# A hybrid decoder layer on eight cores: the first stage without its barrier, with x, small tables and first weights issued in another order

### Which function is being tuned?

```python
def mixer_layer(x, c, buf_a, buf_b, s0, ada_w, ada_b, norm_pre, w_in, ...):
    mod = jax.nn.silu(c) @ ada_w + ada_b              # D_MODEL = 1024
    shift, scale, gate = jnp.split(mod, 3, axis=-1)
    h = rmsnorm(x, norm_pre) * (1.0 + scale[:, None]) + shift[:, None]
    proj = h @ w_in                                   # 1024 -> 10256
    # A: short gated convolution;  B: gated delta rule, 8 heads, chunked scan
    ...
    merged = jax.nn.sigmoid(gA) * yA + jax.nn.sigmoid(gB) * yB
    y = x + gate[:, None] * rmsnorm(merged @ w_o, norm_post)
    return y, new_buf_a, new_buf_b, S
```

### What was edited?

The first stage becomes four functions that are called at the head of the second block, so the block's end with its barrier is gone. SyncE issues x without waiting for modulation weights, the tables hvb, tri and sels behind it; vecs and tiles 1, 3, 5 and 7 of x are issued on ScalarE's queue. GpSimd issues the four parts of wA right behind the four modulation weights, then w_head, w_ab and the masks. Tiles 4 to 7 of x and c have other places in the arena; tiles 4 to 7 lie where ring buffers of the scan come later, so that wA's place is free. The turns of n >= 8 use four banks, not six. The first projections wait for their tokens, and the planner gets landing times for these loads.

```diff
 def projs():
-                    first = f_tokens(nb) if u == 1 else [("F", 0, "lh1")] if u == 2 else []
+                    first = f_tokens(nb) if u == 1 else [("F", 0, "lh1")] if u == 2 else [("F", nb, "in")] if u == 0 else []
+                    if u == 0:
+                        first.append(("F", 0, "wh"))
...
 def branch_a():
-                        yield st("pe", k(f"pa{j}", nb), 0.9, *load, *(f_tokens(nb) if v == 1 else []), reader=k(ev, nb))
+                        yield st("pe", k(f"pa{j}", nb), 0.9, *load, *(f_tokens(nb) if v == 1 else [("F", nb, "in"), ("F", j, "wA")] if v == 0 else []), reader=k(ev, nb))
...
     def f_squares():
+        for nb in range(2):
+            yield st("dma", ("F", nb, "in"), 0.5 + 3.2 * nb)
+        for j, us in ((0, 0.5), (1, 2.0), (3, 3.5), (2, 5.0)):
+            yield st("dma", ("F", j, "wA"), us)
+        yield st("dma", ("F", 0, "wh"), 9.0)
...
     def f_rates():
-        yield st("dma", ("F", 0, "wab"), 4.0)
+        yield st("dma", ("F", 0, "wab"), 10.0)
...
-        fx = [arena_t[:, i * D:(i + 1) * D] for i in range(8)] + ...
+        fx = [arena_t[:, (zr0_off if i >= 4 else 0) + i % 4 * D:(zr0_off if i >= 4 else 0) + (i % 4 + 1) * D] for i in range(8)] + ...
...
-        c17 = arena_t[:, zr0_off:zr0_off + D]
+        c17 = fx[16]
...
         def turn_bank(n):
-            return B[n % ROT] if n < 16 else B[2 + n % 4]
+            return B[n % ROT] if n < 8 else B[2 + n % 4]
...
+        def first_sync(sp):
+            sp.dma_start(out=c17[0:1, :], in_=cp_d).then_inc(s_c, 16)
+            sp.dma_start(out=c17[1:17, :], in_=cs).then_inc(s_c, 16)
+            sp.dma_start(out=ident[:], in_=ident_d).then_inc(s_id, 16)
+            for i in (0, 2, 4, 6, *range(8, NT)):
+                if i == 16:
+                    sp.wait_ge(p_ct, 1)
+                sp.dma_start(out=fx[i] if i < 16 else fx[i][0:NS, :], in_=...).then_inc(s_x[i], 16)
+            sp.dma_start(out=hvb[:], in_=hvb_d).then_inc(s_hv, 16)
+            sp.dma_start(out=tri, in_=tri_d).then_inc(s_tri, 16)
+            sp.dma_start(out=sels, in_=sels_d).then_inc(s_tri, 16)
+
+        def first_gpsimd(g):
+            for i in range(4):
+                g.dma_start(out=ada[i], in_=wt3(ada_w[i])).then_inc(s_ada[i], 16)
...
+            for j in (0, 1, 3, 2):
+                g.dma_start(out=wA[:, j], in_=wt3(w_bra[0, j])).then_inc(s_wA[j], 16)
+            g.dma_start(out=wts[0][:], in_=wt3(w_head[0])).then_inc(s_w[0], 16)
+            g.dma_start(out=wab, in_=wt3(w_ab)).then_inc(s_wg, 16)
+            g.dma_start(out=maskb[:], in_=maskb_d).then_inc(s_mk, 16)
+            g.dma_start(out=sel24[:], in_=sel24_d).then_inc(s_mk, 16)
+            g.dma_start(out=mkb[:].rearrange("p t l n -> p (t l n)"), in_=mks_d).then_inc(s_mk, 16)
+            for i in (3, 7):
+                scale_x(g, i, i // 2)
+
+        def first_scalar(act, tables):
+            act.dma_start(out=vecs[:], in_=vecs_d).then_inc(s_vecs, 16)
+            for i in (1, 3, 5, 7):
+                act.dma_start(out=fx[i], in_=xp[i * 128:(i + 1) * 128, :]).then_inc(s_x[i], 16)
+            act.wait_ge(s_c, 32)
...
+        def first_tensor(pe):
...
+                if n >= ROT:
+                    evicted(pe, n - ROT if n < 12 else n - 4)
+                turn(pe, n)
+
+        def first_vector(dve):
...
+            modulated(0)
+            for i in (0, 1):
+                scale_x(dve, i, 0)
+            modulated(1)
+            scale_x(dve, 2, 1)
+            modulated(2)
+            for i in (4, 5):
+                scale_x(dve, i, 2)
+            modulated(3)
...
         with nc.Block() as block:
             @block.sync
             def _(sp):
-                sp.dma_start(out=c17[0:1, :], in_=cp_d).then_inc(s_c, 16)
-                sp.dma_start(out=c17[1:17, :], in_=cs).then_inc(s_c, 16)
-                sp.dma_start(out=ident[:], in_=ident_d).then_inc(s_id, 16)
-                sp.dma_start(out=vecs[:], in_=vecs_d).then_inc(s_vecs, 16)
-                sp.dma_start(out=hvb[:], in_=hvb_d).then_inc(s_hv, 16)
-                sp.dma_start(out=tri, in_=tri_d).then_inc(s_tri, 16)
-                sp.dma_start(out=sels, in_=sels_d).then_inc(s_tri, 16)
-                for g in range(4):
-                    sp.wait_ge(s_ada[g], 16)
-                    for i in ((0, 1), (2, 3), (4, 5), (6, 7, 8, 9, 10, 11, 12, 13, 14, 15, 16))[g]:
-                        sp.dma_start(out=fx[i] if i < 16 else fx[i][0:NS, :], in_=...).then_inc(s_x[i], 16)
...
+                first_sync(sp)
...
             @block.gpsimd
             def _(g_):
+                first_gpsimd(g_)
...
-                load_a(0, 0, 1, 3, 2)
-                g_.dma_start(out=maskb[:], in_=maskb_d).then_inc(s_mk, 16)
-                g_.dma_start(out=sel24[:], in_=sel24_d).then_inc(s_mk, 16)
-                g_.dma_start(out=mkb[:].rearrange("p t l n -> p (t l n)"), in_=mks_d).then_inc(s_mk, 16)
+                g_.wait_ge(p_mod, 4)
+                g_.wait_ge(p_t, 16)
+                g_.wait_ge(d_id, 1)
...
             @block.tensor
             def _(pe):
+                first_tensor(pe)
...
-                            if u == 1 and j == JS[0]:
-                                tokens_ready(pe, 2 + nb)
+                            if u < 2 and j == JS[0]:
+                                tokens_ready(pe, 2 * u + nb)
...
-                            if v == 1 and j == 0:
-                                tokens_ready(pe, 2 + nb)
+                            if v < 2 and j == 0:
+                                tokens_ready(pe, 2 * v + nb)
```

More of the change, by code:

```diff
@@ L840, in build_nc @@
         p_f = count("p_f", "m0 m1"); a_f = count("a_f", "sq0 sq1 sqrt"); d_f = count("d_f", "ss eps rec y0 y1 add")
-        fx = [arena_t[:, i * D:(i + 1) * D] for i in range(8)] + [arena_t[:, ring_off + 2048 + i * D:ring_off + 2048 + (i + 1) * D] for i in range(4)]
+        fx = [arena_t[:, (zr0_off if i >= 4 else 0) + i % 4 * D:(zr0_off if i >= 4 else 0) + (i % 4 + 1) * D] for i in range(8)] + [arena_t[:, ring_off + 2048 + i * D:ring_off + 2048 + (i + 1) * D] for i in range(4)]
         fx += [wts[1][:].rearrange("p k n -> p (k n)").bitcast(F32)[:, i * D:(i + 1) * D] for i in range(2)]
@@ L942, in evict_dve @@
                               op0=ALU.mult, op1=ALU.add).then_inc(d_ev, 1)
+        def first_sync(sp):
[5 more added lines that the diff above has]
+                    sp.wait_ge(p_ct, 1)
+                sp.dma_start(out=fx[i] if i < 16 else fx[i][0:NS, :], in_=xp[i * 128:(i + 1) * 128, :] if i < 16 else xsm).then_inc(s_x[i], 16)
+            sp.dma_start(out=hvb[:], in_=hvb_d).then_inc(s_hv, 16)
+            sp.dma_start(out=tri, in_=tri_d).then_inc(s_tri, 16)
+            sp.dma_start(out=sels, in_=sels_d).then_inc(s_tri, 16)
@@ new lines, in first_gpsimd @@
+        def first_gpsimd(g):
+            for i in range(4):
+                g.dma_start(out=ada[i], in_=wt3(ada_w[i])).then_inc(s_ada[i], 16)
+            g.memset(ones_f[:], 1.0).then_inc(g_ones, 1)
+            g.memset(ones_b[:], 1.0).then_inc(g_ones, 1)
+            g.memset(mean_b[:], 1.0 / 128).then_inc(g_ones, 1)
+            g.memset(epsc[:, 0:1], EPS).then_inc(g_ones, 1)
+            g.memset(epsc[:, 1:2], 128 * EPS * EPS).then_inc(g_ones, 1)
+            g.memset(epsc[:, 2:3], 128 * EPS).then_inc(g_ones, 1)
+            g.memset(ssx[:, 16:17], 1.0).then_inc(g_ones, 1)
+            for j in (0, 1, 3, 2):
[7 more added lines that the diff above has]
+                scale_x(g, i, i // 2)
@@ new lines, in first_scalar @@
+        def first_scalar(act, tables):
[3 more added lines that the diff above has]
+            act.wait_ge(s_c, 32)
+            tables.need("silu")
+            act.activation(out=c17[0:17, :], in_=c17[0:17, :], func=AF.Silu).then_inc(a_silu, 1)
+            for p in range(4):
+                square(act, 2 * p)
+                square(act, 2 * p + 1)
+                root(act, tables, p, 2 * p, 2 * p + 2)
+            act.wait_ge(d_mod.sem, d_mod.at(0, "ap"))
+            for n in range(0, 16, 2):
+                evict_act(act, n)
@@ new lines, in first_tensor, with modulate @@
+        def first_tensor(pe):
+            def modulate(g):
+                pe.wait_ge(s_ada[g], 16)
+                if g >= 2:
+                    pe.wait_ge(d_mod.sem, d_mod.at(0, f"m{g - 2}"))
+                for j in range(4):
+                    for k in range(8):
+                        ins = pe.matmul(out=B[6 + g % 2][:, j * 17:(j + 1) * 17], lhsT=ada[g][:, k, j * 128:(j + 1) * 128], rhs=sc17[:, k, :],
+                                        start=(k == 0), stop=(k == 7))
+                ins.then_inc(p_mod, 1)
+            pe.wait_ge(s_id, 16)
+            pe.wait_ge(a_silu, 1)
+            for k in range(8):
+                ins = pe.transpose(out=B[6][:, k * 17:(k + 1) * 17], in_=c17[0:17, k * 128:(k + 1) * 128], identity=ident[0:17, 0:17])
+            ins.then_inc(p_ct, 1)
+            pe.wait_ge(d_ct, 1)
```

(40 more changed lines are left out.)

### What does the profiler show before the change?

One profiled execution on the slowest core, in us unless ns is written; L12 is line 12 of the kernel. 1 busy time (PEld: TensorE's weight loads), 2 busy tenths in 40 slices (PEclk: granted clock), 3 DMA queues, 4 the chain that ended last, 5 costly groups with the idle time before them and its releaser, 6 DMA issues.

```text
span 1207.8 us, 28848 instructions; the slowest of 8 cores (1195.5 to 1207.8 us)
## 1 busy us (share of the span) xinstructions
PE 1060.1 (88%) x8864; PEld 566.2 (47%) x8864; DVE 757.9 (63%) x1379; ACT 715.5 (59%) x1552; POOL 464.1 (38%) x744
## 2 busy tenths in 40 slices
PE   1259999999999999999999998898789689999996
PEld 1235445555555555555555554454434434444442
DVE  0135787898998888779778888787524123332335
ACT  0454578787787888767776866577523233433333
POOL 1023244336445555645555546354614201111110
PEclk9979999999999999989989999898889789999998
DMA  8954235205304432545618324404750562221223
GB/s 143 294 99 84 44 64 72 50 10 87 54 9 72 88 51 43 97 82 79 119 26 149 67 87 63 101 8 120 224 177 1 168 157 71 78 109 58 71 70 139
DMA packets 58939, 108.28 MB, mean 90 GB/s; under 512 B 12876, under 2 KB 39116, under 8 KB 54888
## 3 DMA queue, kind: packets, MB, share of 16 engines
q0 software_dynamic: 9568, 44.36, 22.7%
q1 hardware_dynamic: 49224, 62.09, 17.0%
HBM read 114.17 MB, written 37.08 MB: 125 GB/s over the span
## 4 chain that ended last, share of the span: by engine, by line
PE 67%; issue 9%; ACT 6%; DVE 6%; DMA 3%; POOL 1%; DVEq 0%; ACTq 0%; SPq 0%; POOLq 0%
PE ps_B L1587 15%; PE ps_B L1522 14%; PE ps_B L1716 14%; PE ps_B L1499 4%; PE ps_B L1737 4%; PE ps_B L1638 2%; DMA sb_arena<-xbs_scratch 2%; PE ps_B L1648 2%; DVE sb_arena L2079 2%; ACT L63 1%; PE ps_B L1645 1%; DMA sb_arena<-za_scratch 1%; PE ps_B L1615 1%; PE ps_B L1628 1%; PE ps_B L1549 1%
## 5 line engine op out<-in xcount | busy, mean ns | idle before, releaser
L1587 PE MATMUL ps_B<-sb_hT,sb_arena 128*128 128x512 bf16 x1024 | 268.1, 386 | 16.1 <-DMA sb_arena<-w_bra 7.7
L1522 PE MATMUL ps_B<-sb_hT,sb_wt 128*128 128x512 bf16 x1024 | 268.3, 385 | 3.5 <-DVE sb_arena L2098 2.3
L2079 DVE SCALAR_TENSOR_TENSOR sb_arena<-sb_arena,sb_vecs 128x1024 f32<-128x1024 f32 x144 | 201.2, 1403 | 4.6 <-POOL sb_arena L1263 3.5
L63 ACT ACT_TABLE_LOAD x105 | 134.7, 1283 | 27.6 <-DVE sb_arena L2194 7.8
L1587 PEld LDWEIGHTS ps_B<-sb_hT,sb_arena 128*128 128x128 bf16 x1024 | 89.0, 99 | 106.2 <-issue 36.6
L1522 PEld LDWEIGHTS ps_B<-sb_hT,sb_wt 128*128 128x128 bf16 x1024 | 89.0, 98 | 83.7 <-issue 13.6
L1940 ACT ACTIVATE sb_arena<-ps_B 128x256 bf16<-128x256 f32 x224 | 87.0, 397 | 57.6 <-PE ps_B L1638 57.2
L1183 POOL TENSOR_TENSOR sb_hT<-sb_arena 128x512 bf16<-128x512 f32 x24 | 30.4, 1268 | 193.0 <-DVE sb_arena L2184 193.0
L1716 PE MATMUL ps_B<-sb_hT,sb_arena 128*128 128x512 bf16 (+1 forms) x512 | 97.1, 333 | 1.8 <-POOL sb_XBs L1357 1.8
L2163 DVE SCALAR_TENSOR_TENSOR sb_arena<-sb_arena,sb_egl,ps_B 128x128 bf16<-128x128 f32 x240 | 74.3, 340 | 31.8 <-PE ps_B L1671 29.9
L2184 DVE TENSOR_TENSOR sb_arena<-ps_B,sb_arena 128x512 f32<-128x512 f32 (+1 forms) x50 | 33.7, 674 | 96.0 <-PE ps_B L1716 95.9
(11 more groups left out here) (279 smaller groups left out, 2164.4 us busy)
## 6 DMA issues: line engine op xcount, KB each, us to landing
sb_arena<-xp SPq DMA_DIRECT2D x30, 512.0 KB, 10.3
sb_wt<-w_head POOLq DMA_DIRECT2D x8, 1024.0 KB, 10.8
sb_arena<-w_bra POOLq DMA_DIRECT2D x32, 256.0 KB, 5.7
S_s<-sb_arena SPq DMA_DIRECT2D x8, 1024.0 KB, 5.8
y_p<-sb_arena SPq DMA_DIRECT2D x16, 512.0 KB, 2.9
sb_arena<-ada_w POOLq DMA_DIRECT2D x5, 1024.0 KB, 17.9
za_scratch<-sb_arena SPq DMA_DIRECT2D x32, 128.0 KB, 3.8
gate_weights_bf<-w_gate POOLq DMA_DIRECT2D x8, 512.0 KB, 9.8
```

The source lines that it names most:

```text
L63: self.act.preload_act_table_set(self.SETS[name])
L1522: ins = pe.matmul(out=B[0][:, :], lhsT=wt[:, k, j * 128:(j + 1) * 128], rhs=hT[:, k, t0:t0 + 512], start=(k == 0), stop=(k == 7))
L1587: ins = pe.matmul(out=B[1][:, :], lhsT=wA[:, j, k, :], rhs=hT[:, k, t0:t0 + 512], start=(k == 0), stop=(k == 7))
L2079: d_c[j].up(dve.scalar_tensor_tensor(out=acc, in0=pres[j][:, t:t + HW], scalar=vecs[:, V_CB + t * 24 + ch:V_CB + t * 24 + ch + 1], in1=acc ...
```

### How fast was the old version?

| | before |
|---|---|
| median of 3 runs (lowest, highest) | 1209.74 us (1207.07, 1342.08) |
| profiled execution, its own time | 1209.65 us |
| its span on the slowest core (all cores) | 1207.8 us (1195.5 to 1207.8) |
| PE busy | 1060.1 us, 88% |
| DVE busy | 757.9 us, 63% |
| ACT busy | 715.5 us, 59% |
| POOL busy | 464.1 us, 38% |
| mean granted TensorE clock, cores 0 to 7 | 0.960 to 0.970 |

### What was predicted before the run?

The prediction took transfers to bound the kernel where the change acts, and TensorE after the first projection. Starting that at 57 instead of 76.84 us saves 20: 1210 - 20 = 1190 us, 8 times in 10 between 1179 and 1203.

### Did it help?

The edit saved 1.2% of the run time.

| | before | after |
|---|---|---|
| median | 1210.20 us (4 runs) | 1196.29 us (4 runs) |
| ratio of after to before, 95% interval | | 0.9883 (0.9857 to 0.991) |
| span of the profiled execution, slowest core (all cores) | 1207.8 us (1195.5 to 1207.8) | 1194.1 us (1186.5 to 1194.1) |
| first projection on TensorE, median of the 8 cores | 75.6 us | 56.3 us |
| last turn of x on TensorE, median of the 8 cores | 104.0 us | 91.2 us |

The medians take in one run on each side (1342.08 and 1220.75 us) in which cores of one die showed a lower clock; the ratio leaves these out. The last two rows say where that is decided: the stretch from the last turn of x to the end takes the same time, so all of the gain is there by 91 us.

A forecast was written before the change was run, and what follows sets the result against it.

The forecast's parts named there:

- the transfers bound the first stage, and their sum: First stage: transfer engines full up to 60 us; fourth modulation weight and x up to tile 7 land together near 46 us.
- The price of eight tiles: Transfers of the first stage: eight tiles of x are 4 MB, at 342 GB/s 12 us.
- the 34 estimated without x: First stage without the change: the fourth modulation weight lands near 34 us (27.40 + 6.7, an estimate).
- The barrier, named in passing and given no price: Before the first projections: their weights are asked for at 70.79 us behind the barrier; no size given for the barrier itself.
- An earlier start passes through to the end: After the first projection: order nearly as before, TensorE bounds the kernel, so the 20 us reach the end.
- in time for their squares: Remaining tiles of x, sharing with the projections' weights: they land by about 68 us, early enough for their squares.
- either way: Whole program: other landing times can make the planner shift the order, moving the time by some us up or down.
- The term for the start: First projection on TensorE: starts at 57 us instead of 76.84, 20 us earlier.
- The forecast of a gain below 2%: Whole kernel: time within 2% of before, given chance 0.67; faster by over 2% was given 0.30.

### Why was the prediction right on the whole, and one step of it wrong?

**What made the kernel faster.** TensorE's first projection starts 19.3 us earlier (75.6 to 56.3 us, medians of the cores), because tiles 0 to 7 of x land together with the modulation weights and branch A's first weights right behind them, while the first stage still runs; 6.5 us of that are given back before x is through, and the rest reaches the end: 12.8 us by these medians, 13.9 in the whole time. From the last turn of x on, the kernel before, the changed one and six variants of it (a part put back or left out) need 1098.6 to 1100.8 us on the median of the cores: the later nine tenths of the kernel took no part that could be told from this spread. The three parts need each other. With the barrier alone put back the ratio to before was 1.0035, with the issue of x alone 0.9992, with branch A's weights alone 0.9976, against 0.9883 for all three. VectorE's new order in the first stage and the four banks of the turns were not tried by themselves. Taking the barrier out of the kernel before, and nothing else, wasn't tried; its trace shows the barrier opening at 70.3 us, right behind the last evictions, so little was there to win.

**That the transfers bound the first stage, and their sum: right.** The forecast was the fourth modulation weight and eight tiles of x together near 46 us, evictions from 48, the first projection at 57. The slowest core showed 44 to 45, 46.9 to 47.9 and 54.84, the median of the cores for the last 56.3. The price of eight tiles, 12 us at 342 GB/s, held: the matmuls on the fourth modulation weight start at 44.2 us on the slowest core and 45.6 on the median, 10 to 12 us behind the 34 estimated without x. The Trainium skill's page "DMA: Bandwidth & Descriptors", section "Queues, rings and completion order", says that an engine takes turns between the queues that have work, a packet at a time; by that rule, the trace agrees, since x, on the queues of SyncE and ScalarE, was served beside GpSimd's weights and neither waited for the other's end: the first tiles were there at 24.72 us, the second and third modulation weight at 26.25 and 36.98.

**The barrier, named in passing and given no price: missed.** The prediction spoke only of weights asked for "behind the barrier". What the change's other parts would have met there is large. With the barrier put back alone the first projection started at 75.0 us and the kernel took 1213.45, 17 us over the change and slower than before: the block's end holds a DRAIN on each engine, and GpSimd's lasted 24.2 us, from 49.4 to 73.7, until its own transfers (weights and masks) had landed, the last at 73.1. With the weights of the first head and of the rates (w_head, w_ab) and the masks issued behind that barrier it lasted 9.7 us, the barrier opened at 58.6 though x was still under way, and the kernel took 1200.35. SyncE's DRAIN took 0.1 us in both. So the barrier's absence is no small overlap: it is what lets GpSimd issue all of its weights ahead of time.

**"An earlier start passes through to the end", and the late tiles of x "in time for their squares": wrong, the step that failed.** From first projection to last turn the kernel needs 34.9 us where before it needed 28.4. Two causes were shown. The first is that the late half of x, and on three cores the weights of the first head, come too late. They share the engines with the weights that now come early. On the slowest core tiles 11 and 15 land at 62 and 72 us (68 was forecast for the last), ScalarE waits 7.0 us for tiles between 54 and 92 us (5.0 and 2.0 in the waits of the trace), the evictions of projections stand behind those squares in its list, and TensorE loses time and clock (eight matmuls 3.57 us instead of 1.89). On three cores it waits 2.0 to 2.6 us for the weights of the first head instead. With half of the first weights left out the start stayed at 56.3 and the stretch fell to 30.1 us, so the late transfers are worth up to 4.8 of it.

The second cause is the planner's new list. With the landing times, and so the list, of the kernel before, and the transfers of the change, the stretch took 32.1 us, 2.8 less. Part of it shows as a wait of TensorE's for one addition on VectorE, 2.9 us on the slowest core and 1.2 to 2.9 on five others; with the old list it is 0.9 on every core. The two prices make 7.6 together where 6.5 was lost. Two other stretches set them right: with the barrier put back, where ScalarE waits for no late tile, the new list's stretch took 30.9 us, against 28.4 for the old list in the kernel before. So the new list costs 2.5 to 2.8 us and the late transfers 3.7 to 4.0 (32.1 - 28.4, 34.9 - 30.9). The 4.8 above may hold some of TensorE's start as well: with the halved weights the first eight matmuls took 1.89 us, with the barrier put back, after 17.6 us of idle time on the slowest core, 3.57. The prediction had named the list as something that moves the time "either way" and taken it for nothing.

**The time.** 1190 was forecast, from a gain of 20; 1196.29 was measured, from a gain of 13.9. The term for the start was right within 1 us on the median of the cores (20 against 19.3) and 2 us short on the slowest (22.0); the missing term is the 6.5 us given back, and with it the time is still inside the range, 1179 to 1203. The forecast of a gain below 2% came true.

### What carries over to other kernels?

Before transfers are moved ahead on GpSimd's queue, look at the next block end or barrier: its DRAIN on GpSimd waits for them (24.2 us here), so the barrier has to go, or only those may be issued ahead of it that land by then. In a stage that the transfers fill, an earlier start of the compute is worth only what the last of the data allows: ask when the last tile lands, and not only the first, and count the bytes that were pulled in front of it. When the order of the work comes from a planner, a change of its inputs is a change of its own, to be priced against the old list.

### What did the runs show of the hardware?

- A DRAIN on GpSimd waits for the transfers that GpSimd issued: 24.2 us with weights and masks outstanding, 9.7 us when w_head, w_ab and the masks were issued later, 1.7 us when all had landed. It ended at 73.7 and 58.4 us in the first two, GpSimd's last transfer landed at 73.1 and near 58.0. SyncE's DRAIN with tiles of x still under way took 0.09 and 0.12 us.
- TensorE, after two groups of eight matmuls with waits of 1.6 and 3.6 us behind them, ran eight 128x512 matmuls in 3.57 us and not 1.89: the lower level, 1.2 GHz. Over the cores of the changed kernel the second wait was 2.1 to 3.6 us on five, which then took 2.68 to 3.57 us, and 0.8 to 1.1 us on three, which took 1.89. With half of the weights left out the second wait was 0.84 us and the eight matmuls took 1.89 on every core, and on the slowest core the granted clock of the stretch from 60 to 70 us was 1.00 and not 0.66.
- SyncE's issuing can itself become slow: its first eight tiles of x were issued within 5.6 us, the next two took 16.5, with most of these, GpSimd's weights and ScalarE's tiles still under way. What held it was not tested.

```profile
2.30 5.61 SPq L958 DMA_DIRECT2D sb_arena<-xp  x8
...
7.95 16.52 SPq L958 DMA_DIRECT2D sb_wt<-xp  x2
```
